# Own tokens in two column parts, and 24 short-convolution pieces ahead of the first projection

**Profile.** How to read it: one execution, slowest core, us unless ns; L and a number is a source line. 1 busy time by engine, 2 the same in 40 slices (tenths; PEclk the granted TensorE clock), 3 DMA queues, 4 the chain that set the end, 5 groups by cost and what they waited for, 6 DMA issues and landing times.

```text
span 1939.9 us, 30074 instructions; the slowest of 8 cores (1930.1 to 1939.9 us)
## 1 busy us (share of the span) xinstructions
PE 1865.3 (96%) x11582; PEld 1131.9 (58%) x11582; DVE 1068.8 (55%) x1183; ACT 744.5 (38%) x814; POOL 109.0 (6%) x177
## 2 busy tenths in 40 slices
PE   0899999999999999999999999999999999999997
PEld 0555455555566666666666656556565565656565
DVE  4888788888751111123564454563546546354557
ACT  5568797878860110101224313222131221313244
POOL 0000000000000000000000000000000000000025
PEclk9999999999999999999999999999999999999999
DMA  9986845136363344446384444435344342544404
GB/s 268 263 230 138 157 134 109 23 66 109 66 127 77 66 81 93 69 84 117 87 138 79 75 78 75 76 55 97 67 84 80 66 87 49 104 71 82 70 18 174
DMA packets 40173, 193.63 MB, mean 100 GB/s; under 512 B 3936, under 2 KB 16480, under 8 KB 20832
## 3 DMA queue, kind: packets, MB, share of 16 engines
q0 software_dynamic: 18432, 132.65, 39.2%
q1 hardware_dynamic: 21600, 59.05, 9.5%
HBM read 315.94 MB, written 8.39 MB: 167 GB/s over the span
## 4 chain that ended last, share of the span: by engine, by line
PE 91%; DMA 3%; DVE 2%; ACT 2%; issue 1%; SPq 1%; POOL 0%; DVEq 0%; ACTq 0%; POOLq 0%
PE ps L664 31%; PE ps L419 17%; PE ps L684 13%; PE ps L500 11%; PE ps L454 9%; PE ps L620 6%; PE ps L716 2%; PE ps L520 1%; DMA xm<-xmT 1%; DMA xT<-xpT 1%; DMA slab<-w_inp 1%; PE ps L538 1%; PE ps L634 1%; SPq L1487 1%; DVE xr L1398 0%
## 5 line engine op out<-in xcount | busy, mean ns | idle before, releaser
L664 PE MATMUL ps<-h2T,slab 128*128 128x342 bf16 x4128 | 600.6, 307 | 0.0
L664 PEld LDWEIGHTS ps<-h2T,slab 128*128 128x128 bf16 x4128 | 399.9, 97 | 200.5 <-issue 2.9
L684 PE MATMUL ps<-gated,slab 128*128 128x512 bf16 x1152 | 250.1, 379 | 0.0
L454 PE MATMUL ps<-hT,slab 128*128 128x342 bf16 (+1 forms) x1456 | 226.6, 310 | 4.7 <-ACT sb_c L802 2.1
L1385 DVE TENSOR_TENSOR xr<-ps,xr 128x1024 f32<-128x1024 f32 x144 | 172.2, 1220 | 97.5 <-PE ps L684 97.5
L419 PE MATMUL ps<-hT,slab 128*128 128x342 bf16 x1488 | 223.2, 308 | 0.0
L1353 DVE SCALAR_TENSOR_TENSOR acv<-upv,par_s,acv 128x1024 f32<-128x1024 f32 x88 | 112.8, 1281 | 194.7 <-ACT acv L994 194.6
L454 PEld LDWEIGHTS ps<-hT,slab 128*128 128x128 bf16 x1456 | 142.8, 98 | 87.1 <-issue 8.0
L684 PEld LDWEIGHTS ps<-gated,slab 128*128 128x128 bf16 x1152 | 112.8, 98 | 134.6
L419 PEld LDWEIGHTS ps<-hT,slab 128*128 128x128 bf16 x1488 | 144.8, 97 | 73.4
L1353 DVE SCALAR_TENSOR_TENSOR acg<-upg,par_s,acg 128x1024 f32<-128x1024 f32 x88 | 112.8, 1281 | 117.8 <-ACT acg L994 117.7
(11 more groups left out here) (143 smaller groups left out, 1821.0 us busy)
## 6 DMA issues: line engine op xcount, KB each, us to landing
slab<-w_up POOLq DMA_DIRECT2D x44, 1024.0 KB, 8.4
slab<-w_inp POOLq DMA_DIRECT2D x36, 1024.0 KB, 10.1
slab<-w_dn POOLq DMA_DIRECT2D x22, 1024.0 KB, 10.2
xt<-xw SPq DMA_DIRECT2D x16, 1024.0 KB, 9.6
xm<-xmT SPq DMA_DIRECT2D x16, 514.0 KB, 15.3
xs<-xmT SPq DMA_DIRECT2D x48, 171.0 KB, 7.1
xf<-xpT SPq DMA_DIRECT2D x16, 512.0 KB, 17.4
wst<-w_lx SPq DMA_DIRECT2D x8, 1024.0 KB, 13.3
```

The source lines that it names most:

```text
L454: last = pe.matmul(ps[:, bk, 0:c1 - c0], lhsT=wv[:, k, w0:w0 + 128], rhs=hT[:, k, c0:c1], start=(k == 0), stop=(k == KC - 1))
L664: last = pe.matmul(ps[:, 3 * wi + g, 0:GW], lhsT=wv[:, k, wi * 128:wi * 128 + 128], rhs=h2T[:, g, k, :], start=(k == 0), stop=(k == KC - 1))
L684: last = pe.matmul(ps[:, d0 + nb, :], lhsT=wd[cl // 2][:, cl % 2, m * 128:(m + 1) * 128], rhs=gated[H % 2][:, cl, nb * 512:(nb + 1) * 512] ...
```

**Starting point.**

| | us |
|---|---|
| median of 3 runs | 1939.88 (1939.75 to 1954.97) |
| profiled execution | 1941.53 |
| its span on the slowest core (core 6) | 1939.9 |
| TensorE matmul busy | 1865.3 (96%) |
| VectorE busy | 1068.8 (55%) |
| ScalarE busy | 744.5 (38%) |
| GpSimd busy | 109.0 (6%) |

**Reference program.**

```python
h = rmsnorm(x, g_mix)                                  # D_MODEL = 2048
p = h @ w_in
# lru_x, lru_gate, sc_b, sc_c, sc_v (1024 columns each), gate_lru, gate_sc (2048 each)
xc = causal_dwconv(lru_x, lru_conv_w) + lru_conv_b
y_lru = rg_lru(xc, lru_wa, lru_ba, lru_wx, lru_bx, lru_lambda)
y_lru = (gelu(lru_gate) * y_lru) @ lru_w_out
y_sc = (sc_b * causal_dwconv(sc_c * sc_v, sc_conv_w)) @ sc_w_out
merged = sigmoid(gate_lru) * y_lru + sigmoid(gate_sc) * y_sc
x = x + merged @ w_o
h = rmsnorm(x, g_ffn)
u = causal_dwconv(h @ ffn_w_up, ffn_conv_w)
x = x + (silu(u[..., :D_FF]) * u[..., D_FF:]) @ ffn_w_down
return rmsnorm(x, g_final)
```

**Patch.** The own tokens are loaded in two parts, columns 0 to 685 (A) of all 16 blocks and then columns 686 to 1027 (B). Each part has its own squares, sum, ones product, root and h; GpSimd adds most of the squares of B. Four pieces of part A follow h; the first slabs are asked for when block 10 of B has landed, and the chunks of window 0 behind the last block of B. 24 pieces (`HEAD`, with the banks of `HEAD_BANK`) stand ahead of projection 0, none behind projection 1, and the units get 48 where they had 55. The gate weights are loaded behind the chunks of window 0.

```diff
-SC = [("sc", c, p, t) for c in range(8) for p in "cvb" for t in range(3)]
-NSTART = 5
+
+
+CA = T3[2]
+ALL_SC = [("sc", c, p, t) for c in range(8) for p in "cvb" for t in range(3)]
+HEAD = [("sc", c, p, t) for c, p in ((0, "c"), (0, "v"), (0, "b"), (1, "c")) for t in range(2)]
+HEAD += [("sc", c, p, 2) for c, p in ((0, "c"), (0, "v"), (0, "b"), (1, "c"))]
+HEAD += ALL_SC[12:24]
+NCHASE = 4
+HEAD_BANK = (0, 1, 2, 3, 4, 5, 6, 0, 1, 2, 3, 7, 1, 2, 4, 5, 3, 6, 0, 7, 1, 2, 6, 7)
...
-    rest = list(SC[NSTART:])
-    pre = [[rest.pop(0) for _ in range(7)], [rest.pop(0) for _ in range(5)], [rest.pop(0)]]
+    rest = list(ALL_SC[24:])
     plan = [[[], [], []] for _ in range(NU)]
     for i in range(24):
-        for _ in range(2 if i in (6, 14) else 1):
-            plan[i][0].append(rest.pop(0))
+        plan[i][0].append(rest.pop(0))
         if i < 22:
             plan[i][1].append(rest.pop(0))
-        if i in (0, 5, 9, 13, 18):
+        for _ in range((5, 5).count(i)):
...
-        xm_off = [R_D + 4128 * k for k in range(8)] + [R_D + O_SC + 4128 * k for k in range(2)]
+        xm_off = [R_D + O_SC + 4128 * k for k in range(2)] + [R_D + 4128 * k for k in range(8)]
         xm_off += [R_Z + 4128 * k for k in range(3)] + [R_E + 3 * SLAB + 8256 + 4128 * k for k in range(3)]
         xm = [at("xm%d" % k, [128, WM], F32, xm_off[k]) for k in range(KC)]
-        sq0 = [at("sqa%d" % i, [128, WM], F32, R_E + 3 * SLAB + 4128 * i) for i in range(2)]
+        sqA = [at("sqa%d" % i, [128, CA], F32, R_E + 3 * SLAB + 2752 * i) for i in range(2)]
+        sqB = [at("sqb%d" % i, [128, WM - CA], F32, R_E + 3 * SLAB + 1376 * i) for i in range(5)]
+        saccP = at("sacc_p", [128, WM - CA], F32, R_E + 3 * SLAB + 1376 * 5)
...
+        rowA = ps[:, 5:7, 0:CA // 2]
+        rowB = ps[:, 7, 0:WM - CA]
+
+        def sqB_of(k):
+            return sqB[k - 1 if k < 3 else (k - 2) % 5]
...
+            def head_waits(n):
+
+                if n in (7, 8):
+                    pe.wait_ge(scc_out, n - 6)
+                elif n in (9, 10):
+                    pe.wait_ge(cv_done, n - 8)
+                elif n == 11:
+                    pe.wait_ge(h_done, 2 * KC)
+                elif n == 12:
+                    pe.wait_ge(scc_out, 3)
+                elif n == 13:
+                    pe.wait_ge(cv_done, 3)
+                elif n in (14, 15, 16):
+                    pe.wait_ge(z_done, n - 13)
+                elif n in (17, 18, 19):
+                    pe.wait_ge(scc_out, n - 13)
+                elif n in (20, 21):
+                    pe.wait_ge(cv_done, n - 16)
+                elif n == 22:
+                    pe.wait_ge(z_done, 6)
+                elif n == 23:
+                    pe.wait_ge(scc_out, 8)
...
+                    if n == 2 * NCHASE:
+                        pe.wait_ge(h_done, KC + k + 1)
...
-            for b, n in enumerate((512, 512, 4)):
-                pe.matmul(ps[:, 5 + b, 0:n], lhsT=onesf[:, :], rhs=sacc0[:, 512 * b:512 * b + n],
-                          start=True, stop=True).then_inc(result, 1)
+            for b in range(2):
+                last = pe.matmul(rowA[:, b, :], lhsT=onesf[:, :], rhs=sacc0[:, CA // 2 * b:CA // 2 * (b + 1)],
+                                 start=True, stop=True)
+            last.then_inc(result, 1)
 
             wait_slab(("in", 8))
             wv0 = slab_view(("in", 8), 16)
             for k in range(KC):
                 pe.wait_ge(h_done, k + 1)
-                for n in range(NSTART):
-                    c0, c1 = sc_cols(SC[n])
-                    w0 = sc_slab(SC[n])[1]
-                    last = pe.matmul(ps[:, n, 0:c1 - c0], lhsT=wv0[:, k, w0:w0 + 128], rhs=hT[:, k, c0:c1],
+                for n in range(NCHASE):
+                    c0, c1 = sc_cols(HEAD[n])
+                    w0 = sc_slab(HEAD[n])[1]
+                    last = pe.matmul(ps[:, HEAD_BANK[n], 0:c1 - c0], lhsT=wv0[:, k, w0:w0 + 128], rhs=hT[:, k, c0:c1],
                                      start=(k == 0), stop=(k == KC - 1))
                     if k == KC - 1:
                         last.then_inc(result, 1)
-            for p in PRE[0] + PRE[1]:
+            pe.wait_ge(macc_done, KC + 1)
+            pe.matmul(rowB, lhsT=onesf[:, :], rhs=sacc0[:, CA:WM], start=True, stop=False)
+            pe.wait_ge(maccp_done, KC - 4)
+            pe.matmul(rowB, lhsT=onesf[:, :], rhs=saccP[:, :], start=False, stop=True).then_inc(result, 1)
+            for p in HEAD[NCHASE:]:
                 piece(p)
             lx_project(0)
             lx_project(1)
...
-            piece(PRE[2][0])
             pe.wait_ge(gw_in, 32)
             for i in range(NU):
                 pe.wait_ge(xcb_done, i + 1)
                 if i >= 1:
                     pe.wait_ge(tanh_done, 2 * i)
                 else:
-                    pe.wait_ge(cv_done, 2)
+                    pe.wait_ge(rs0_out, 1)
...
-                act.wait_ge(xm_in[k], 16)
+                act.wait_ge(xmA_in[k], 16)
                 if k >= 3:
                     act.wait_ge(macc_done, k - 2)
-                dst = sacc0[:, 0:WM] if k == 0 else sq0[k % 2][:, :]
-                act.activation(out=dst, in_=xm[k][:, :], func=AF.Square).then_inc(msq_done, 1)
+                dst = sacc0[:, 0:CA] if k == 0 else sqA[k % 2][:, :]
+                act.activation(out=dst, in_=xm[k][:, 0:CA], func=AF.Square).then_inc(msq_done, 1)
             act.wait_ge(const_done, 8)
-            act.wait_ge(result, RESULT_NO[("bc0", 0)])
-            act.activation(out=ps[:, 5, :], in_=ps[:, 5, :], func=AF.Ln, scale=1.0 / D, bias=sm[:, 72:73]).then_inc(mln_done, 1)
-            act.wait_ge(result, RESULT_NO[("bc0", 2)])
-            act.activation(out=own_row(512, WM), in_=own_row(512, WM), func=AF.Ln, scale=1.0 / D,
-                           bias=sm[:, 72:73]).then_inc(mln_done, 1)
+            act.wait_ge(result, RESULT_NO[("bcA",)])
+            act.activation(out=rowA, in_=rowA, func=AF.Ln, scale=1.0 / D, bias=sm[:, 72:73]).then_inc(mln_done, 1)
+            act.wait_ge(mln_done, 1)
+            act.activation(out=rowA, in_=rowA, func=AF.Exp, scale=-0.5).then_inc(mrs_done, 1)
+            act.wait_ge(macc_done, KC - 1)
+            for k in range(KC):
+                act.wait_ge(xmB_in[k], 16)
+                if k in (7, 8):
+                    act.wait_ge(macc_done, KC + k - 7)
+                elif k >= 9:
+                    act.wait_ge(maccp_done, k - 8)
+                dst = sacc0[:, CA:WM] if k == 0 else saccP[:, :] if k == 3 else sqB_of(k)[:, :]
+                act.activation(out=dst, in_=xm[k][:, CA:WM], func=AF.Square).then_inc(msq_done, 1)
+            act.wait_ge(result, RESULT_NO[("bcB",)])
+            act.activation(out=rowB, in_=rowB, func=AF.Ln, scale=1.0 / D, bias=sm[:, 72:73]).then_inc(mln_done, 1)
             act.wait_ge(mln_done, 2)
-            act.activation(out=own_row(0, WM), in_=own_row(0, WM), func=AF.Exp, scale=-0.5).then_inc(mrs_done, 1)
+            act.activation(out=rowB, in_=rowB, func=AF.Exp, scale=-0.5).then_inc(mrs_done, 1)
+            act.wait_ge(h_done, KC + 1)
+            read_piece(HEAD[0])
+            read_piece(HEAD[1])
...
+            read_piece(HEAD[8])
             scale_weights(1)
+            sc_acc(0)
...
+                dve.tensor_tensor(out=sacc0[:, 0:CA], in0=sacc0[:, 0:CA], in1=sqA[k % 2][:, :], op=ALU.add).then_inc(macc_done, 1)
+            for k in range(1, 3):
+                dve.wait_ge(msq_done, KC + k + 1)
+                if k == 2:
+                    dve.wait_ge(macc_done, KC)
+                dve.tensor_tensor(out=sacc0[:, CA:WM], in0=sacc0[:, CA:WM], in1=sqB_of(k)[:, :], op=ALU.add).then_inc(macc_done, 1)
             dve.wait_ge(mrs_done, 1)
             for k in range(KC):
-                dve.scalar_tensor_tensor(out=hT[:, k, :], in0=xm[k][:, :], scalar=colp(P_G1 + k),
-                                         in1=own_row(0, WM), op0=ALU.mult, op1=ALU.mult).then_inc(h_done, 1)
+                dve.scalar_tensor_tensor(out=v2(hT[:, k, 0:CA]), in0=v2(xm[k][:, 0:CA]), scalar=colp(P_G1 + k),
+                                         in1=rowA, op0=ALU.mult, op1=ALU.mult).then_inc(h_done, 1)
+            dve.wait_ge(mrs_done, 2)
+            for k in range(KC):
+                dve.scalar_tensor_tensor(out=hT[:, k, CA:WM], in0=xm[k][:, CA:WM], scalar=colp(P_G1 + k),
+                                         in1=rowB, op0=ALU.mult, op1=ALU.mult).then_inc(h_done, 1)
...
-                    late = len(PLAN[i][1]) if acc_place(i, 2) is None else PLAN[i][1].index(("sc", acc_place(i, 2), "b", 0))
+                    late = next((n for n, p in enumerate(PLAN[i][1]) if p[2:] == ("b", 0)), len(PLAN[i][1]))
                     for p in PLAN[i][1][:late]:
                         read_piece(p)
                     conv_tap(i + 1, 2)
+                    narrow(i + 1)
                     for p in PLAN[i][1][late:]:
                         read_piece(p)
-                    narrow(i + 1)
...
```

(126 more changed lines are left out.)

**After the run.** New time over old: 1.0109, so slower.

| | before | changed |
|---|---|---|
| median | 1940.42 us (7 runs) | 1962.49 us (7 runs) |
| ratio to before | | 1.0109, 95% interval 1.009 to 1.0127 |
| span of the profiled execution | 1939.9 us | 1960.9 us |
| TensorE busy | 1865.3 us | 1869.5 us |

The kernel is 1.1% slower. A few executions of either kernel ran 10 to 16% slower, one die at a lower clock: they are in the medians, but the ratios leave them out.

The account below looks back on a forecast made before the run. TensorE was taken to set the time after about 100 us, with only the front movable: 15 us gained, less 1 (row product), 7 (third slab) and 2 (copy waits), is 5 us less, near 1935 us; range 1926 to 1943.

Parts of the forecast that it names:

- 15 - 1 - 7: Up to projection 0: about 15 us gained, 1 us given back for the extra row product, 7 us for the third slab's stall.
- TensorE sets the time, what can move is the front: TensorE nearly always busy after about 100 us; before, it waits 37.5 us for the sum of squares, 8.9 us for the first slab.
- The first slab at 40 to 42 us: First weight slab, issued some 4 us earlier and ahead of competing loads, expected at 40 to 42 us, not 50.3: 9 us gained.
- About 3 us of the chase are waits for h: Chase behind h: 80 products take 14.78 us, 48 later ones 7.12 us, so about 3 us were counted as waits to gain.
- About 15 us gained up to projection 0: 9 us from the first slab, 3 us from the chase, and partly filling the 5 us between chase and first projection.
- the extra row product: Additional row product in the changed kernel, counted as about 1 us given back.
- The third slab, an estimated stall of 7 us: Its slot is free only after the tenth head piece and the thirteenth needs it, 4.7 us later; landing took 12.0 to 22.5 us.
- I allow 2 us of new waits: In the units, where VectorE is busy 42.8 of 50 us: 2 us of new waits for its bfloat16 copy.
- no longer cover the units: Seven pieces, 16.6 us of products, move ahead of the projection and leave the units barer; 2 us of new waits allowed.
- The strongest slow case in the forecast: Third slab takes 22.5 us under full transfers, a stall of 18 us, and barer units add 5 us: 1949 us.

**Why the prediction was wrong.**

The forecast was 1935 us in a range of 1926 to 1943 us; measured were 1962.49 us, ratio 1.0109.

The main cause of the slowdown is that VectorE and ScalarE, each in its own fixed order, stood, directly or through each other, behind weights that had not landed, so that what TensorE wanted next came late. First the third weight slab: TensorE stood 9.5 us for it, and VectorE 11.23 us with it, in order behind the reading of a piece, and ScalarE 10.63 us for VectorE, which held the squares of window 0. Then VectorE stood 5.43 us for projection weights that TensorE uses only behind the gates of unit 1, and the bfloat16 copy for those gates came behind them; TensorE waited 8.6 us for that copy. With the third slab given room of its own and VectorE's scaling of the last projection weights moved one unit later, the ratio fell from 1.0109 to 1.0006: 1.03 of the 1.09%. The slab alone brought it to 1.0055 (about 10.5 us); the scaling, moved on top of it, the other 0.49% (about 9.5 us). That the scaling moved in this way would help without the early slab was not tried. The loads of the window's chunks also started 16.3 us later; what this alone costs no run shows.

The times of two kernels are compared below at equal work of TensorE: each short-convolution piece done more by a point counts 2.37 us (16 products of 148 ns). By that measure the forecast had the kernel 7 us ahead at projection 0 (15 - 1 - 7) and 2 us worse from there on. Measured, it was 0.3 us behind at projection 0 and lost 20.7 us after it.

Point by point:

- **"TensorE sets the time, what can move is the front."** Held for where: 20.0 of the 21.0 us are lost by the gates of unit 2, at 184 us. But it was read as TensorE's own front. A second chain runs beside it: own tokens, room free, chunk loads, squares, sums, weight scaling. Before, the chunk sums ended at 99.8 us and TensorE wanted the sum at 101.4 us, 1.6 us of slack. The seven pieces moved ahead give that chain 16.6 us more, but it ended 20.6 us later, at 120.4 us.
- **The first slab at 40 to 42 us, worth 9 us.** Landed at about 45.2 us, worth 5.1 us: it was asked for at 32.89 us, 1.9 us earlier than before and not 4, and took 12 us. SyncE needed 18.0 us to issue the sixteen B loads.
- **"About 3 us of the chase are waits for h."** Misread. The chase, the first pieces that follow h block by block, took 14.78 us for 80 products before, but TensorE did not wait in it. By stretch of 10 us of the kernel before (length; TensorE busy with its products, weight loads, VectorE, ScalarE, GpSimd; granted clock, DMA share, GB/s):

```profile
50.00:60.00 10.00, 9.63 (x47) 5.60 (x48) 10.00 (x9) 4.20 (x9) 0.00 (x0) 1.00 1.01 221
60.00:70.00 10.00, 10.00 (x71) 6.70 (x69) 6.88 (x9) 4.28 (x8) 0.54 (x1) 1.00 0.99 297
```

  TensorE is busy from its first product on, with fewer products in the same time: 8 from 52 to 54 us and 16 from 58 to 60 us. The row gives the granted clock as 1.00 in both stretches, so why the first products are slow stays open. In the changed kernel they are as slow (8 from 46 to 48 us, 16 from 53 to 55 us), and its 64 products took 11.91 us: 2.4 us more than 148 ns each, before 2.9 us. The 3 us of this term were not there to gain.
- **About 15 us gained up to projection 0, 14 after the extra row product.** With the third slab in room of its own the lead there was 11.7 us, but from other parts: 5.8 us from the earlier start on weights, nothing from the chase (12.39 us for 64 products), and about 6 us from the gaps between the chase and projection 0, which closed. That the sum came near is partly luck.
- **The third slab, an estimated stall of 7 us.** The mechanism was right: the slot came free at 72.85 us, two pieces before the slab was needed, and TensorE stood 9.5 us. What was left out is who else stood: VectorE 11.23 us and ScalarE 10.63 us, in order behind the reading of that piece, so the chunk sums and all behind them slipped, and the next products took 0.28 us each and not 0.148 (granted clock 0.54 in that stretch, between the levels of 2.4 and 1.2 GHz). The slab loaded early gave 10.5 us at the end.
- **"I allow 2 us of new waits" for the bfloat16 copy.** This is the step that failed. From projection 0 to the gates of unit 2 the changed kernel lost 19.7 us (from 0.3 to 20.0 us behind): 13.9 us of waits and most of the rest in products at the lower clock. Over the whole span the copy's waits rose from 2.6 to 10.9 us and those for the tanh from 1.1 to 5.7 us, and pieces behind them took 4.13 us, not 2.48 us. The allowance came from a busy share, 42.8 of 50 us, which says nothing of an engine that stands in order behind a transfer: VectorE waited until 146.74 us for weights that TensorE uses only behind the gates of unit 1, with the copy for those gates behind them.
- **Not in the forecast at all: when the chunk loads may start.** Their wait was in the diff (`h_done` at `KC + b + 3`, part B of h). They started at 61.14 us and not at 44.80 us.
- **The seven pieces "no longer cover the units".** They chose the place of the loss. With the own tokens still in two parts but 17 pieces ahead and full units the kernel was as slow (1.0105): the 8.6 us wait ahead of unit 1 was gone, and 16.2 us of waiting stood at the sum of squares.

The strongest slow case in the forecast, 1949 us, had the right names with other sizes: 18 us for the slab stall (9.5 measured) and 5 us for the bare units (19.7 us lost from projection 0 to unit 2). It added the slab stall to TensorE's time alone and never moved the other chain with it.

What stays open: with the slab early and the scaling one unit later the kernel is level with the one before and not faster, though it leads by 11.0 us at projection 0. Its trace shows that lead shrinking to 1.4 us by the gates of unit 2: 2.05 us of waiting for the sum of squares, 1.1 us for the first copy, 3.85 us for a tanh, and slower products behind it (4.17 us for a piece). Whether chunk loads that start at 45 us would keep it was not run.

**What to carry to other kernels.**

Before a bottleneck engine is started earlier, find what it next needs from the other engines, and when they end; its lead is worth no more than their slack, here 1.6 us, and 16.6 us more by the pieces moved ahead of the sum. In an engine that works in order, as VectorE did here in its 11.23 us, every wait is a wait of all that stands behind it, so a reading of a late tile or a scaling of late weights belongs behind the work that the bottleneck wants next. When work is moved from behind a point to ahead of it, compare two kernels at equal work done; the raw times of one point do not show who leads.

**What the runs showed of the hardware.**

The same 1 MB slab load took 12.1 us at the shortest and 28.0 us at the longest up to 190 us in the changed kernel (median 18.0; in the kernel before 9.9 to 22.5, median 14.7), with chunk or projection-weight loads of another queue beside it:

```profile
DMA to landing us min/median/max: 12.1/18.0/28.0
```

The Trainium skill, "DMA: Bandwidth & Descriptors", section "Queues, rings and completion order", says that each DMA engine takes turns between the queues that have work. That fits a slab that shares its time with loads asked for by SyncE, though no run here took the other queue away.

Long waits cost TensorE more than themselves. Behind 8.6 us a piece took 4.13 us at a granted clock of 0.62 to 0.70, behind 3.85 us (early slab and scaling one unit later) 4.17 us, and behind 1.11 us the usual 2.48 us. Waits of about 2 us went either way: behind 2.06 us, at 83 us in the kernel before, three pieces took 8.84 us where three others took 7.12 us (granted 0.83 from 80 to 90 us). Behind a wait of 2.05 us each, the four products of the sum of squares took 3.63 us with the early slab alone and 1.96 us with the scaling moved as well.
